# Expert rows of u and v side by side: one gather of 16 KB rows per slot, each slot weighted by itself, 16 places

### What is the reference?

```python
def peer(h, w_query, sub_keys, u, v):
    ...
        g = jax.nn.softmax(s_fin, axis=-1)
        ue = u[experts]
        ve = v[experts]
        a = jax.nn.gelu(jnp.einsum('thkd,td->thk', ue, xt).astype(jnp.float32))
        return jnp.einsum('thk,thkd->td', (g * a).astype(ve.dtype), ve)

def reference(x, ...):
    h = x
    for layer in range(DEPTH):
        h = h + (diff_attention(...) if layer == 0 else sliding_window_attention(...))
        h = h + peer(rms_norm(h, ffn_norm[layer]), peer_w_query[layer], peer_sub_keys[layer],
                     peer_u[layer], peer_v[layer])
        if layer == N_A_LAYERS - 1:
            k_sh, v_sh = shared_kv(h, kv_norm, kv_w, kv_k_norm)
    return h
```

### Which lines change?

`u` and `v` of an expert are joined on the host to one row of 16 KB, and GpSimd gathers both by one indirect DMA into two neighbouring places of the ring, which has 16 places in place of 15. The last two slots of each layer (TAIL) are gathered as single 8 KB rows, both `u` tiles before both `v` tiles, with indices of their own. Gelu, weight and diagonal are made for one slot at a time, right behind its dot. `g_row` moves into space that the added place overlays.

```diff
--- before.py
+++ after.py
@@ -52,12 +52,13 @@
 
 
 
-RING, WIDE = 8, 15
+RING, WIDE = 8, 16
 UNIT = 2048
 PIECE = UNIT // 2
 SPLITS = 3
 PIECES = D * NB // (P * PIECE)
-G = 4
+DIAGS = 4
+TAIL = 2
 
 WEIGHTS = [("qkv", 3 * D // NB), ("o0", D // NB), ("pq0", D // NB), ("kv", 1)]
 
@@ -74,12 +75,9 @@
 SLOT0 = (0, SLOTS[0])
 
 
-def experts_order(n):
-
-    order = [("u", k) for k in range(G)]
-    for k in range(G, n):
-        order += [("u", k), ("v", k - G)]
-    return order + [("v", k) for k in range(n - G, n)]
+def lone(layer, k):
+
+    return k >= SLOTS[layer] - TAIL
 
 
 def pieces_order(name):
@@ -134,8 +132,9 @@
 
 
 def _ring_experts(layer):
-    for kind, k in experts_order(SLOTS[layer]):
-        _ring(kind + str(layer), k)
+    for k in range(SLOTS[layer]):
+        _ring("u" + str(layer), k)
+        _ring("v" + str(layer), k)
 
 
 for _name, _n in WEIGHTS:
@@ -174,9 +173,10 @@
         if _place < RING:
             _place = (FIRST_WIDE + _place) % RING
     _at = _place, by_queue(_name)
-    _seen[_at] = _seen.get(_at, 0) + 1
+    _joined = _name[0] == "v" and not lone(int(_name[1]), RING_ORDER[_unit][1])
+    _seen[_at] = _seen.get(_at, 0) + (not _joined)
     PLACE.append(_place)
-    LANDING.append(_seen[_at])
+    LANDING.append(LANDING[-1] if _joined else _seen[_at])
     PREVIOUS.append(_last.get(_place))
     _last[_place] = _unit
 
@@ -188,6 +188,7 @@
 SELECT_STEPS = DIFF_STEP + 1 + 3
 IDX_STEPS = DIFF_STEP
 STEPS_PER_SLOT = (2, 4)
+FIRST_WEIGHTS = (0, 3)
 STEPS_PER_PIECE = (4, 1)
 GATES_BEHIND = 6
 
@@ -228,13 +229,13 @@
         with ExitStack() as c:
             whi = sb("whi", [P, SPLITS, PIECE], F32R, c)
             wlo = sb("wlo", [P, SPLITS, PIECE], F32R, c)
-        wide_w = sb("wide_w", [P, SPLITS, UNIT])
+            g_row = sb("g_row", [P, D], c=c)
+        wide_w = sb("wide_w", [P, SPLITS + 1, UNIT])
         h = sb("h", [P, D])
         xg = sb("xg", [P, D])
-        g_row = sb("g_row", [P, D])
         with ExitStack() as c:
             hT = sb("hT", [P, KC, 2, 2 * P], F32R, c)
-        wide_h = sb("wide_h", [P, WIDE - RING - SPLITS, UNIT])
+        wide_h = sb("wide_h", [P, WIDE - RING - SPLITS - 1, UNIT])
         ident = sb("ident", [P, P])
         pick = sb("pick", [P, P])
         iota = sb("iota", [P, TOPK])
@@ -298,8 +299,9 @@
                 eq=sb("eq" + tag, [P, 2, TOPK, TOPK], c=c), sel=sb("sel" + tag, [P, 2, nh, TOPK], c=c),
                 gate=sb("gate" + tag, [P, nh, TOPK], c=c), gsum=sb("gsum" + tag, [P, nh], c=c),
                 ginv=sb("ginv" + tag, [P, nh], c=c), gates=sb("gates" + tag, [P, slots], c=c),
-                idx=sb("idx" + tag, [P, slots], U32, c=c), ua=sb("ua" + tag, [P, slots], c=c),
-                ga=sb("ga" + tag, [P, slots], c=c), w=sb("w" + tag, [P, slots], c=c), diag=sb("diag" + tag, [P, G, P], c=c),
+                idx=sb("idx" + tag, [P, slots], U32, c=c), twice=sb("twice" + tag, [P, 2, TAIL], c=c),
+                lone=sb("lone" + tag, [P, 2, TAIL], U32, c=c), ua=sb("ua" + tag, [P, slots], c=c),
+                ga=sb("ga" + tag, [P, slots], c=c), w=sb("w" + tag, [P, slots], c=c), diag=sb("diag" + tag, [P, DIAGS, P], c=c),
                 pqr=sb("pqr" + tag, [P, 2, NB], c=c), pqT=sb("pqT" + tag, [P, 2, 4, P], c=c))
 
         with ExitStack() as c:
@@ -384,14 +386,22 @@
             return (u_done if name[0] == "u" else v_done), SLOT0[int(name[1])] + i + 1
 
         def landing(unit):
-            return landed[by_queue(RING_ORDER[unit][0])][PLACE[unit]]
+            name, k = RING_ORDER[unit]
+            joined = name[0] == "v" and not lone(int(name[1]), k)
+            return landed[by_queue(name)][PLACE[unit - joined]]
 
         def place(unit):
 
             n = PLACE[unit]
             if n < RING:
                 return raw[:, n, :]
-            return wide_w[:, n - RING, :] if n < RING + SPLITS else wide_h[:, n - RING - SPLITS, :]
+            return wide_w[:, n - RING, :] if n < RING + SPLITS + 1 else wide_h[:, n - RING - SPLITS - 1, :]
+
+        def both(unit):
+
+            n = PLACE[unit]
+            at, n = (raw, n) if n < RING else (wide_w, n - RING) if n < RING + SPLITS + 1 else (wide_h, n - RING - SPLITS - 1)
+            return at[:, n:n + 2, :].rearrange("p a b -> p (a b)")
 
         def bias(q):
 
@@ -1125,6 +1135,15 @@
             elif step == 4:
                 mark(nc.vector.tensor_reduce(b["sel"][:, :, head, :], b["eq"][:, :, :, :], AX.X, ALU.add))
             elif step == 5:
+                if head == PICKED[layer] - 1:
+                    last = slice(TOPK - TAIL, TOPK)
+                    for x in range(2):
+                        end = nc.vector.tensor_scalar(b["twice"][:, x, :], b["sel"][:, 1, head, last], 2.0, float(x), ALU.mult, ALU.add)
+                    mark(end)
+                    v.wait_ge(dve_step, marked())
+                    for x in range(2):
+                        nc.vector.scalar_tensor_tensor(out=b["lone"][:, x, :], in0=b["sel"][:, 0, head, last], scalar=2.0 * NKEYS,
+                                                       in1=b["twice"][:, x, :], op0=ALU.mult, op1=ALU.add)
                 nc.vector.scalar_tensor_tensor(out=b["idx"][:, slots], in0=b["sel"][:, 0, head, :], scalar=float(NKEYS),
                                                in1=b["sel"][:, 1, head, :], op0=ALU.mult, op1=ALU.add).then_inc(idx_ready, 1)
             elif step == 6:
@@ -1145,27 +1164,37 @@
             return steps[slot * n:(slot + 1) * n]
 
 
-        def weighted_group(slot):
-
-            return slot // G - 1 if slot % G == 0 and slot >= G else None
+        def weighted_behind(layer, slot):
+
+            first = FIRST_WEIGHTS[layer]
+            return range(slot + 1) if slot == first else [slot] if slot > first else []
 
         def experts_pool(g, layer):
-            for kind, k in experts_order(SLOTS[layer]):
-                unit = RING_AT[kind + str(layer), k]
-                if kind == "u" and k % TOPK == 0:
+            rows = d[f"uv{layer}"]
+            halves = rows.rearrange("e (x n) -> (e x) n", x=2)
+            n = SLOTS[layer]
+            for k in range(n - TAIL):
+                unit = RING_AT[f"u{layer}", k]
+                if k % TOPK == 0:
                     g.wait_ge(idx_ready, PICKED[0] * layer + k // TOPK + 1)
                 wait_free(g, unit)
-                g.indirect_dma_start(place(unit), None, d[kind + str(layer)],
+                wait_free(g, unit + 1)
+                g.indirect_dma_start(both(unit), None, rows,
                                      bass.IndirectOffsetOnAxis(ap=peers[layer]["idx"][:, k:k + 1], axis=0)).then_inc(landing(unit), 16)
+            for x, kind in enumerate("uv"):
+                for y in range(TAIL):
+                    unit = RING_AT[f"{kind}{layer}", n - TAIL + y]
+                    wait_free(g, unit)
+                    g.indirect_dma_start(place(unit), None, halves,
+                                         bass.IndirectOffsetOnAxis(ap=peers[layer]["lone"][:, x, y:y + 1], axis=0)).then_inc(landing(unit), 16)
 
         def experts_dve(v, layer, mark, marked):
-            b, w0 = peers[layer], SLOT0[layer] // G
-            def weights(j):
-                slots = slice(j * G, (j + 1) * G)
-                v.wait_ge(gelu_done, w0 + j + 1)
+            b = peers[layer]
+
+            def weights(k):
+                v.wait_ge(gelu_done, SLOT0[layer] + k + 1)
                 v.wait_ge(dve_step, marked())
-                nc.vector.tensor_tensor(b["w"][:, slots], b["ga"][:, slots],
-                                        b["gates"][:, slots], ALU.mult).then_inc(w_ready, 1)
+                nc.vector.tensor_tensor(b["w"][:, k:k + 1], b["ga"][:, k:k + 1], b["gates"][:, k:k + 1], ALU.mult).then_inc(w_ready, 1)
 
             for k in range(SLOTS[layer]):
                 unit = RING_AT[f"u{layer}", k]
@@ -1173,11 +1202,10 @@
                 rows = place(unit)
                 nc.vector.tensor_tensor_reduce(out=rows, in0=rows, in1=xg[:, :], scale=1.0, scalar=0.0, op0=ALU.mult,
                                                op1=ALU.add, accum_out=b["ua"][:, k:k + 1]).then_inc(u_done, 1)
-                if weighted_group(k) is not None:
-                    weights(weighted_group(k))
                 for head, step in steps_behind(layer, k):
                     select_step(v, layer, head, step, mark, marked)
-            weights(SLOTS[layer] // G - 1)
+                for w in weighted_behind(layer, k):
+                    weights(w)
 
         def gate_exp(a, layer, head):
             a.wait_ge(diffs_ready, PICKED[0] * layer + head + 1)
@@ -1185,33 +1213,27 @@
             nc.scalar.activation(gate, gate, ACT.Exp).then_inc(eg_ready, 1)
 
         def experts_act(a, layer, norm):
-            b, s0, w0 = peers[layer], SLOT0[layer], SLOT0[layer] // G
+            b, s0 = peers[layer], SLOT0[layer]
             spread = (ident[:, :], copies[:, 0:OWN])[layer]
             if layer == 1:
```

(31 more changed lines are left out.)

### What did one profiled run look like?

The page is one execution under the profiler, slowest core; times in us unless marked ns, Lnnn a source line. Parts: engine busy times, 40 slices in busy tenths (PEclk is TensorE's granted clock), DMA queues, the critical chain, the costliest instruction groups (busy, mean ns, idle before and its releaser), DMA issues.

```text
span 1595.5 us, 10128 instructions; the slowest of 8 cores (1567.2 to 1595.5 us)
## 1 busy us (share of the span) xinstructions
PE 1090.6 (68%) x3558; PEld 538.1 (34%) x3558; DVE 722.4 (45%) x1182; ACT 333.4 (21%) x645; POOL 479.8 (30%) x382
## 2 busy tenths in 40 slices
PE   5979999989676766666766676766654776622333
PEld 3757778656332222222222222222221421200000
DVE  5747677356855444544443433333321120363332
ACT  4637676354310101011010000000000120020000
POOL 2041120000584344444444444344310000273320
PEclk9989999999899888999899989898987986655555
DMA  9976575498999999999999999999999799999998
GB/s 294 294 235 198 198 241 184 160 300 260 291 329 330 334 332 328 332 330 337 331 335 335 337 336 335 328 337 334 322 326 330 258 315 337 336 336 338 333 339 278
DMA packets 68849, 485.19 MB, mean 304 GB/s; under 512 B 8288, under 2 KB 8464, under 8 KB 10560
## 3 DMA queue, kind: packets, MB, share of 16 engines
q0 software_dynamic: 48736, 343.71, 65.1%
q1 hardware_dynamic: 20064, 140.85, 26.4%
HBM read 483.48 MB, written 1.05 MB: 304 GB/s over the span
## 4 chain that ended last, share of the span: by engine, by line
DMA 56%; PE 28%; issue 6%; POOL 5%; another core or an unknown queue 2%; DVE 2%; ACT 1%; POOLq 0%; DVEq 0%; ACTq 0%
DMA raw<-in_v,idx 19%; DMA wide_h<-in_v,idx 14%; DMA wide_w<-in_v,idx 13%; PE ps L1226 8%; PE ps L489 4%; PE ps L491 4%; PE ps L490 4%; PE ps L477 3%; DMA wide_w<-in_u,idx 3%; DMA raw<-in_pq 2%; DMA wide_w<-in_pq 2%; POOL raw L1158 2%; PE ps L930 1%; DMA bias_sb<-bias_rows 1%
## 5 line engine op out<-in xcount | busy, mean ns | idle before, releaser
L1226 PE MATMUL ps<-raw,diag 128*128 128x512 f32 (+1 forms) x664 | 325.4, 770 | 240.5 <-DMA raw<-in_v,idx 202.9
L1174 DVE CUSTOM_DVE_ANT_0 raw<-raw,xg 128x2048 f32<-128x2048 f32 x86 | 197.1, 2292 | 302.0 <-DMA raw<-in_u,idx 302.0
L1226 PEld LDWEIGHTS ps<-raw,diag 128*128 128x128 f32 (+1 forms) x664 | 118.4, 208 | 445.7 <-issue 365.0
L1226 PE MATMUL ps<-wide_h,diag 128*128 128x512 f32 (+1 forms) x352 | 162.2, 729 | 114.4 <-DMA wide_h<-in_v,idx 92.1
L1158 POOL DMA_INDIRECT raw<-in_u,idx x86 | 139.4, 1621 | 260.5 <-PE ps L1226 210.4
L427 DVE TENSOR_TENSOR wlo<-raw,whi 128x1024 fp32r<-128x1024 f32 x128 | 164.7, 1290 | 89.7 <-ACT whi L420 89.0
L489 PE MATMUL ps<-whi,hT 128*128 128x512 f32 x384 | 163.8, 427 | 15.1 <-DVE wlo L427 13.0
L1226 PE MATMUL ps<-wide_w,diag 128*128 128x512 f32 (+1 forms) x264 | 121.7, 772 | 67.1 <-DMA wide_w<-in_v,idx 57.6
L1174 DVE CUSTOM_DVE_ANT_0 wide_h<-wide_h,xg 128x2048 f32<-128x2048 f32 x41 | 94.0, 2292 | 136.5 <-DMA wide_h<-in_u,idx 136.5
L420 ACT ACTIVATE whi<-raw 128x1024 fp32r<-128x1024 f32 x128 | 133.6, 1055 | 97.7 <-PE ps L491 91.1
L491 PE MATMUL ps<-whi,hT 128*128 128x512 f32 x384 | 152.8, 398 | 0.0
(11 more groups left out here) (242 smaller groups left out, 944.0 us busy)
## 6 DMA issues: line engine op xcount, KB each, us to landing
raw<-in_qkv SPq DMA_DIRECT2D x48, 1024.0 KB, 15.3
raw<-in_o SPq DMA_DIRECT2D x25, 1024.0 KB, 5.8
raw<-in_pq SPq DMA_DIRECT2D x25, 1024.0 KB, 11.4
raw<-in_bq SPq DMA_DIRECT2D x9, 1024.0 KB, 6.3
bias_sb<-bias_rows POOLq DMA_DIRECT2D x32, 128.0 KB, 9.9
raw<-in_kv SPq DMA_DIRECT2D x4, 1024.0 KB, 16.5
wide_h<-in_bq SPq DMA_DIRECT2D x4, 1024.0 KB, 14.9
wide_h<-in_o SPq DMA_DIRECT2D x4, 1024.0 KB, 26.2
```

The costliest lines, as they stand in the source:

```text
L1174: nc.vector.tensor_tensor_reduce(out=rows, in0=rows, in1=xg[:, :], scale=1.0, scalar=0.0, op0=ALU.mult, op1=ALU.add, accum_out=b["ua"][:, ...
L1226: last = nc.tensor.matmul(to, peers[layer]["diag"][:, k % G, 0:width], place(unit)[:, q * NB:(q + 1) * NB], start=(k == 0), stop=(k == n - 1))
```

### What were the times without the change?

| what | before |
|---|---|
| time, median of 3 executions | 1589.38 us (1588.0 to 1601.87) |
| span of the profiled execution, slowest of 8 cores | 1595.5 us (cores: 1567.2 to 1595.5) |
| PE busy | 1090.6 us, 68% |
| DVE busy | 722.4 us, 45% |
| ACT busy | 333.4 us, 21% |
| POOL busy | 479.8 us, 30% |
| moved by DMA | 485.19 MB, mean 304 GB/s; of it 343.71 MB by GpSimd's queue |
| chain that ended last, by engine | DMA 56%, PE 28%, issue 6%, POOL 5% |

### Did it help?

New time over old: 0.990, so faster.

The changed kernel took 1575.45 us (median of 4 executions, 1574.54 to 1580.48). Against the kernel before, the ratio is 0.990, with a 95% interval of 0.9868 to 0.9932. The ratio is made from undisturbed executions alone; the kernel before has a disturbed one of 1623.39 us, which lifts its plain median of 4 to 1595.62 us. The granted TensorE clock does not tell the two apart: 0.85 on the mean of the cores in both.

What follows compares the result with a forecast made beforehand. The transfer of the gathers' bytes was taken to bound the expert stages. Half of both 0 to -3 us (added place) and up to 6 us (longer rows) made -5 us: 1584 us, range 1556 to 1598.

Steps and rivals of the forecast that it cites:

- What bounds the kernel: Expert stages: byte transfer binds the gathers, DMA engines 99 to 100% occupied at 330 to 337 GB/s; the change moves the same bytes.
- The rate term: Gathers of the expert stages: longer rows might cost slightly less per byte, bounded at 0.6%, 6 us, of which half was taken.
- The strongest way to the other side: Gathers: fixed time per row; 16 KB rows raise 335 to 350 GB/s, 43 us go, 1546 us; faster by over 1%: 0.28.
- GpSimd: Gather issue: halved gathers take about 0.94 us of GpSimd from each slot, but nothing of it is on the path.
- the hold of a pair: Ring: pair held 6.8 us plus about 2 us for the next issue; over 12 MB stay requested, no transfer gap.
- the end: End: still a v landing and one 1.74 us group of matmuls behind it; weighting each slot at once gives nothing.
- the opposite outcome: Start of a stage: pairs starve the queue, giving about 1605 us; slower by over 1% had chance 0.10.
- The stage change: Where a stage changes: one more place saves at most one 3.1 us unit, counted as 0 to -3 us.
- The sum: Whole kernel: half of both the 0 to -3 us and the 6 us bound, -5 us, giving 1584 us.
- the two outcomes that had 0.28 and 0.62: Whole kernel: faster by over 1% had chance 0.28, within 1% had 0.62.

### Why was the prediction right in direction and short in size?

The kernel was forecast to get 5 us faster; it got 14 us faster by the medians (1589.38 to 1575.45 us), 1.0% by the ratio.

Main cause of the outcome: one gather of 16 KB rows moves the experts' bytes faster than two gathers of 8 KB rows, in stretches where the DMA engines are occupied 99% of the time. On one chip the rate in layer 0 rose from 338.2 to 342.8 GB/s, and in layer 1 from 339.0 to 345.1. That is about 15 of the 19.2 us by which the two expert layers and the work between them got shorter on the mean of the cores; the slowest core's time fell by 12.9 us there. A packet of 16 KB held its DMA engine for 759.0 ns, two of 8 KB for 768.0. With the join alone undone the kernel took 1.0055 times the time of the kernel before (1581.63 against 1573.39 us), so without it the change would have been a loss.

**What bounds the kernel.** The prediction said that the transfer of bytes bounds the expert stages. That held: DMA share 0.99 before and after, and DVE's idle time before its dots still ended by DMA (237.8 of 238.5 us for the tiles in the weight ring, `raw`). The HBM Reference page of the Trainium skill (Specifications) gives about 358 GB/s as a core's share of the memory that it has in common with another core. The trace agrees in that no mean rate here passed it: 335 to 347 GB/s.

**The rate term, sized too small.** The prediction held that "ordered weight tiles at 337 beside random rows at 335 bound the share of locality at 0.6%, 6 us", took half of that and of a few microseconds of other savings, and came to 5 us. This is the step that failed. The window of weight tiles is no bound, because those tiles also come in 8 KB rows: it leaves the row's own cost in. It compared one property (order) while the change moves two: rows are twice as long, and jumps between them half as many. Nor did it bound order. Measured on one chip in layer 0, with the experts' rows chosen so that they lie scattered or in order: 8 KB rows scattered 338.4 GB/s, in order 342.0 (1.1% more, not 0.6%), 16 KB rows 345 either way. The strongest way to the other side named the fixed time per row, but gave it 43 us by a rate picked freely (350 GB/s); the rate gain that the runs showed is worth 15 us.

**GpSimd, the hold of a pair, the end.** The prediction said that fewer gathers free nothing on the path, that pairs held for 6.8 us and 2 more leave enough requested to keep the transfers going, and that weighting each slot at once gives nothing at the end. The runs agree. GpSimd's busy time halved, 479.8 to 248.8 us, and the DMA share stayed at 0.99. In a slot of the kernel after, at 900 us, a pair was held for 8.3 us from the start of its dot, 1.5 us more than the sum, as the matmuls took 4.97 us and not 3.67. And with the weights made for four slots at once, and all else as changed, the ratio to the kernel before was 0.9904, where the change as it is has 0.990 and 0.9918. The price of the opposite outcome, about 1605 us if pairs starve the queue at a stage's start, had no working behind it; that starving showed in small, as 1.5 to 3 us more of idle time at the start of each expert stage.

**The stage change, -3 us for one more place.** The prediction gave the added place of the ring up to 3 us. The size of the idle gain was near that (4.0 us, good to about 1), but by luck, as the cause was another. With two gathers of 8 KB rows and the same 16 places the pause of the DMA queues behind layer 0 stayed (9.4 us idle; 8.5 us in the kernel before). With joined rows it fell to 0.1 us, and 1.5 to 3 us each came back at the start of the two expert stages. So the place did not close the pause; the joined rows did, by the way two queues share the engines (last part).

**The sum.** 1584 us was forecast; the kernel took 1575 us, inside 1556 to 1598, a range that reached 33 us under the kernel before. The move of 1.0% lay on the line between the two outcomes that had 0.28 and 0.62. In hindsight, with the measured gain in rate, 1589.4 - 15.2 = 1574 us would have been the centre.

What stays open: why the change without the join is 0.55% slower than the kernel before. About 3.6 us of it are idle time of the queues, by a comparison over two chips; whether order, place or early weights cost the rest wasn't tried apart. Why a long row's packet takes less than two short ones, whether in the DMA engines or in the memory, is open too, and so is the share of scatter in it: the split by order in layer 0 (about half) does not hold in layer 1, and its kernel with scattered 16 KB rows also made weights by fours.

### What carries over to other kernels?

Where a gather saturates the DMA engines, lay rows that are fetched by the same index side by side: from 8 to 16 KB a row was here still worth 1.4 to 2.0% of the rate in layer 0. To bound what longer rows can bring, compare rows of different length, not ordered with scattered rows of one length. And when two queues are busy at once, a longer row also shifts bandwidth to its queue: look at which of the two the next stage waits for.

### What did the runs show of the hardware?

Two busy queues share the DMA engines by packets, not by bytes. While the last gathers of layer 0 are in flight, SyncE's weight loads (8 KB rows, q1) run beside them (q0). The DMA view, 1,180 to 1,200 us, of the kernel with two gathers of 8 KB rows:

```profile
q0 software_dynamic: 468, 3.39, 52.6%
q1 hardware_dynamic: 471, 3.34, 47.0%
...
raw<-in_bq SPq DMA_DIRECT2D x3, 1024.0 KB, 13.5
```

The same view and stretch of the kernel after (first profile):

```profile
q0 software_dynamic: 322, 4.43, 64.3%
q1 hardware_dynamic: 323, 2.38, 33.9%
...
raw<-in_bq SPq DMA_DIRECT2D x3, 1024.0 KB, 35.4
```

Packets are one to one in both (468 to 471, 322 to 323), but with 16 KB rows among the gathers q0 gets 4.43 MB and q1 2.38. The weights for the next stage, which nobody waits for yet, take 35.4 us to land where they took 13.5 (q1 moved 29% less in the stretch; the rest of the longer landing wasn't told apart). The gathers, on which the end of layer 0 hangs, come sooner.

This lasts some 30 us: from 1,200 to 1,210 us, when the last two slots' 8 KB rows are in flight, the counts are 225 and 227 and the bytes 1.70 and 1.60 MB.

From the issue of the last gather to layer 0's last matmul it took 82 to 86 us on the cores of the kernel before, 84 to 90 us with two gathers, and 69 to 71 us after. What fills that time, on one chip and the mean of 8 cores: from the issue of the last gather to the last gathered row, q0 brought 13.6 MB in the kernel before and 13.3 MB after, and beside it q1 12.2 MB before and 8.8 MB after. Those 3.4 MB are 10 us at 340 GB/s (an estimate), and the time fell by 11.4 us. The time also hangs on how many gathers are outstanding: with the weights by fours, where 9.9 MB of gathers were left, it was 49 to 51 us to the last matmul.

Before, SyncE had issued what the ring could take when layer 0 ended (it waited for TensorE to free places, up to 9.3 us at a time), and the queues ran half empty; after, they still have loads to bring, and the pause is gone.

The Trainium skill says in "DMA: Bandwidth & Descriptors" (Queues, rings and completion order) that an engine goes round its queues packet by packet. If each queue's packets hold equally many rows, by that rule the counts of two busy queues come out even, and here they do: the trace, which counts each row as a packet, agrees.

Two chips differed by more than a third of the effect: the kernel before took 1578.46 us on one and 1573.39 us on the other, so a change of 1% is read from a ratio within one chip.
